# Unused products on TensorE between the routing steps of a two-layer hybrid decoder

## Chip, cores and metric

One core of one Trainium2 chip. The time is the device time of the core for one execution, in microseconds (us). A profiled execution gives the rows; its own time lies beside the times of the runs in the table below. TensorE's clock has two levels here, 1.2 and 2.4 GHz; the profile prints the granted clock as a share of the upper one, so 0.50 is 1.2 GHz and 1.00 is 2.4 GHz.

## What is computed

512 tokens of width 1024 pass through two layers. Layer 0 mixes tokens with a gated linear recurrence, layer 1 with causal differential attention; both also attend to a fixed memory, project out, and end in a mixture of experts. The change touches only the way from the output projection into the experts, which both layers have:

```python
h = h + jnp.concatenate([tok, mo], axis=-1) @ w_out[i]
h = h + hier_moe(rmsnorm(h, norm_ffn_g[i]), w_group[i], w_router[i], w_exp1[i], w_exp3[i], w_exp2[i])
...
g_idx = jnp.argmax(g_logits, axis=-1)            # one of 4 groups
top_v, top_i = lax.top_k(e_in, TOP_K_INNER)      # 2 of the 4 experts in it
hid = jax.nn.silu(a) * u * gates[:, :, None]     # 16 experts, 1024 -> 2 x 256 -> 1024
```

## The kernel before

The kernel is written engine by engine, with semaphores between the engines; each engine runs its own list of instructions in the order in which the code gives them. Tokens lie in four tiles of 128 rows. Every large float32 product is made of three products of high and low parts (high by high, high by low, low by high), in the number format fp32r; the small and exact ones, such as turning a tile against the identity, are plain float32.

From the output projection on, a layer goes like this.

- `output(L)` on TensorE (PE) makes the output products, turns the normed rows (`turn_tile_rows`), makes the 20 router logits of each tile (`logits`) and turns these back (`logits_back`). The last of these, for tile 3, ends PE's work ahead of the routing.
- `routing(L)` on VectorE (DVE) is a chain of some 25 small operations on the logits (lines 1232 to 1257): the best group, the two best experts, a selection matrix `sel`. Semaphore `r_sel` tells PE that it is there.
- `routing(L)` on PE (lines 1748 to 1753) then makes two rank products (lines 1750 and 1751: how many earlier tokens chose the same expert, and how many there are in a tile) in bank 5 of PSUM and raises `r_rank`. DVE, which meanwhile makes the gate weights (lines 1260 to 1266), copies them (line 1269) and works out a slot number for each token (lines 1270 to 1276).
- Slot lists: for each expert DVE compares the slot numbers with 0 to 127 (`hot_pair`, line 1287, two experts at a time, semaphore `r_hot`), PE multiplies the result with the token numbers (`slot_tokens`, four products of 2 columns, semaphore `r_idx`), and DVE turns two columns into row numbers for two experts (`row_numbers`, lines 1294 and 1295, semaphore `r_idxi`). `row_numbers` of a pair waits for both lists of the pair, and the next `hot_pair` stands behind it on DVE. Six experts (`AHEAD`) are listed before the first expert starts, so three pairs.
- GpSimd (POOL) gathers the tokens' rows from DRAM by these numbers (`gather`, line 526); the first two gathers need the first pair only, the next two the second pair.
- `experts_pe(L)` then runs the 16 experts. `turn(e)` turns the gathered rows (line 1762, eight products of 128 columns), ScalarE (ACT) copies the high part (line 939), DVE the low part (line 1318), `up(e)` makes 24 products of 512 columns (line 1800), and the down products (line 1522, eight records of 512 columns) and the turned hidden values (line 1776) of the neighbours follow.

`up(e)` reads the expert's weights in `up_hi` and `up_lo`. Of expert 0 the low part of the first half is made by DVE and the high part by ACT ahead of the norm of the same layer; semaphore `up_low[0]` counts it, and both stay as they are until `up(0)` is done. Bank 7 of PSUM holds the second half of tile 3's output and its turned rows; both are read before the logits of tile 3, and the next to write in it are the down products of the experts.

Of the kernel before, what the change touches and what calls it, by code (L numbers as in the profile page):

```python
# [20 lines left out]
P = 128  # L21
# [11 lines left out]
NE = NG * EPG  # L33
# [61 lines left out]
def build(nc, x, mem, units, experts, gate_w, vecs, router, diff_l, rel_bias, final_g, ffn_g, onehot, out):  # L95
    ctx = ExitStack()
    with ctx:
# [13 lines left out]
        def sem(name):  # L111
            return ctx.enter_context(nc.semaphore(name))
# [75 lines left out]
        def ab(i, n=1):  # L188
# [15 lines left out]
             for place in (expw[:, 1, 4 * D:5 * D], expw[:, 1, 5 * D:6 * D], xs_all[:, 8 * T:10 * T],  # L204
# [17 lines left out]
        up_lo = [[expw_part[:, 0, h * HALF:(h + 1) * HALF] for h in range(2)],  # L222
                 [expw_part[:, 1, h * HALF:(h + 1) * HALF] for h in range(2)],
                 [ring_lo[:, h, :] for h in range(2)]]
        up_hi = [[arena_part[:, 4 * D + h * HALF:4 * D + (h + 1) * HALF] for h in range(2)],
                 [ring_hi[:, h, :] for h in range(2)],
                 [ring_hi[:, 2, :], ring_lo[:, 2, :]]]
# [42 lines left out]
        def bank(i):  # L270
            return ps[:, i, :]
# [25 lines left out]
        up_high, up_low = sem("up_high"), [sem("up_low0"), sem("up_low1")]  # L297
# [1193 lines left out]
        def _(pe):  # L1491
            mm = nc.tensor.matmul
# [26 lines left out]
            def chain(dst, pairs):  # L1519
                pairs = list(pairs)  # L1520
                for k, (lhsT, rhs) in enumerate(pairs):
                    ins = mm(dst, lhsT, rhs, start=(k == 0), stop=(k == len(pairs) - 1))  # L1522
                return ins
# [28 lines left out]
            def logits_back(L, t):  # L1552

                pe.wait_ge(r_ltev, t + 1 + NT * L)
                ins = nc.tensor.transpose(bank(2 * t)[:, P:P + NG + NE], lgT[:, t * P:(t + 1) * P], ident[0:NG + NE, 0:NG + NE])
                if t == NT - 1:
                    ins.then_inc(r_lg, 1)
# [141 lines left out]
            def output(L):  # L1699
# [44 lines left out]
                logits(L, 3)  # L1744
                logits_back(L, 3)

            def routing(L):

                pe.wait_ge(r_sel, 1 + L)
                mm(bank(5)[:, 0:64], before[:, :], sel.rearrange("p t e -> p (t e)"), start=True, stop=True)  # L1750
                mm(bank(5)[:, 64:128], ones[:, :], sel.rearrange("p t e -> p (t e)"), start=True, stop=True).then_inc(r_rank, 1)
                for e in range(AHEAD):
                    slot_tokens(L, e, 2 * e)

            def slot_tokens(L, e, column):
                pe.wait_ge(r_hot, e + 1 + NE * L)
                chain(bank(3)[:, column:column + 2], ((onesl[e % 2][:, c, :], tok2[:, c, e, :]) for c in range(NT))
                      ).then_inc(r_idx, 1)
# [204 lines left out]
            memory_attention(0)  # L1963
            output(0)
            routing(0)
            experts_pe(0)
            pe.wait_ge(e_yev, NE - 1)
# [8 lines left out]
            diff_attention(project_b())  # L1976
            output(1)
            routing(1)
            experts_pe(1)
            overflow(1)  # L1980
# [85 lines left out]
```

## Time and profile before

| what | us |
| --- | --- |
| runs: median of 3 (lowest, highest) | 966.69 (966.21, 969.53) |
| profiled execution: its time | 966.59 |
| its span on the core | 964.9 |
| outside the span | 1.69 |
| PE busy, share of the span | 86% |
| mean granted clock of PE | 0.923 |

The span is cut into stretches by the profile's times, which count from the span's start. A row of the timeline has the start, the length, the engine and line, what is written and read, how many records are merged, and in brackets how long the engine stood idle before it and which operation ended that. Records of matmuls overlap, so what one costs is read from start to start. A row of the chain has start, length, and what the end of the kernel was waiting for at that time.

### The profile page before, as it was taken

What the parts mean: (1) busy time and instruction counts of PE and PEld (TensorE: products, weight loads), DVE (VectorE), ACT (ScalarE), POOL (GpSimd) and SP (SyncE); (2) the same over time, 40 slices, a digit from 0 to 9 for tenths busy, and PEclk for the clock granted to TensorE, in tenths of its full rate; (3) what the DMA queues carried; (4) which work ended last, traced back from release to release, by engine and by line L of the source; (5) the groups of instructions that cost most, each with busy time, mean ns of one, the idle gap of its engine ahead of it and who ended that gap; (6) DMA issues with size and microseconds to landing.
All of it is one profiled execution on the core that took longest, in us unless ns stands there. A gap on an engine that the chain in (4) does not pass through costs nothing.

```text
span 964.9 us, 10402 instructions
## 1 busy us (share of the span) xinstructions
PE 825.6 (86%) x3928; PEld 603.3 (63%) x3928; DVE 435.7 (45%) x650; ACT 470.7 (49%) x694; POOL 401.9 (42%) x258
## 2 busy tenths in 40 slices
PE   4899998899389999997699998867898499999970
PEld 3666665578267676665577896555676366776740
DVE  1667787723455554424600003745233545454416
ACT  4446767723156566533522224856633155665621
POOL 2410000260146766631324343775650347677532
PEclk9899999899699999999599999976999599999995
DMA  8222236011759999867125222000014469999826
GB/s 294 88 79 72 101 104 235 23 44 60 274 193 337 354 375 356 340 220 303 68 88 218 88 88 87 1 1 1 23 44 160 178 268 337 363 365 366 306 80 258
DMA packets 35667, 174.58 MB, mean 181 GB/s; under 512 B 8320, under 2 KB 10016, under 8 KB 19360
## 3 DMA queue, kind: packets, MB, share of 16 engines
q1 hardware_dynamic: 23600, 152.10, 42.5%
q0 software_dynamic: 9984, 19.13, 5.7%
q10 hardware_dynamic: 2032, 2.67, 0.8%
q8 instruction: 32, 0.52, 0.2%
q14 instruction: 19, 0.16, 0.1%
HBM read 164.82 MB, written 24.25 MB: 196 GB/s over the span
## 4 chain that ended last, share of the span: by engine, by line
PE 70%; ACT 7%; DVE 7%; POOL 5%; DMA 5%; issue 4%; SPq 0%; DVEq 0%; POOLq 0%; ACTq 0%; PEldq 0%
PE ps L1522 35%; PE ps L1800 19%; PE ps L1708 7%; DMA ring<-in_units 3%; PE ps L1762 3%; POOL ring_low L499 1%; PE ps L1535 1%; ACT ring_high L713 1%; DMA xs_all<-xs_rows,small 1%; PE ps L1910 1%; POOL hnT_low L505 1%; PE ps L1919 1%; PE ps L1776 1%; DMA arena<-expert_rows 1%; POOL hnT L595 1%
## 5 line engine op out<-in xcount | busy, mean ns | idle before, releaser
L499 POOL TENSOR_TENSOR ring_low<-ring,ring_high 128x2048 fp32r<-128x2048 f32 (+1 forms) x17 | 76.6, 4513 | 114.5 <-ACT ring_high L713 90.7
L1522 PE MATMUL ps<-expw,hnT 128*128 128x512 f32 x256 | 115.3, 593 | 0.6 <-ACT hnT L948 0.6
L1522 PE MATMUL ps<-expw_low,ring_high 128*96 128x512 f32 (+1 forms) x256 | 105.1, 410 | 7.5 <-issue 3.7
L1522 PE MATMUL ps<-expw_low,ring_low 128*96 128x512 f32 (+1 forms) x256 | 100.6, 393 | 0.0
L1522 PE MATMUL ps<-hnT_low,ring_high 128*96 128x512 f32 (+1 forms) x256 | 100.5, 392 | 0.0
L713 ACT ACTIVATE ring_high<-ring 128x2048 fp32r<-128x2048 f32 (+1 forms) x27 | 47.9, 1784 | 84.5 <-DMA ring<-in_units 84.5
L1800 PE MATMUL ps<-ring_high,arena_low 128*128 128x512 f32 x240 | 80.8, 405 | 2.8 <-DVE arena_low L1318 2.8
L537 POOL TENSOR_TENSOR expw_low<-expw,arena_low 128x2048 fp32r<-128x2048 f32 x12 | 61.8, 5153 | 37.2 <-ACT arena_low L693 37.2
L1522 PEld LDWEIGHTS ps<-expw,hnT 128*128 128x128 f32 x256 | 46.3, 190 | 47.4 <-issue 47.2
L1800 PE MATMUL ps<-expw_low,arena_low 128*128 128x512 f32 x176 | 70.7, 402 | 0.0
L1800 PE MATMUL ps<-arena_low 128*128 128x512 f32 x192 | 65.4, 413 | 4.7 <-DVE arena_low L1318 4.7
L537 POOL TENSOR_TENSOR ring_low<-ring,ring_low 128x2048 fp32r<-128x2048 f32 x10 | 48.6, 4865 | 37.3 <-ACT ring_low L693 37.3
L1522 PEld LDWEIGHTS ps<-expw_low,ring_high 128*96 128x96 f32 (+1 forms) x256 | 45.1, 176 | 28.7 <-issue 14.0
L537 POOL TENSOR_TENSOR expw_low<-expw,ring_high 128x2048 fp32r<-128x2048 f32 x10 | 48.6, 4865 | 32.9 <-ACT ring_high L693 32.9
L1427 DVE SCALAR_TENSOR_TENSOR expw<-ps,memT 128x512 f32<-128x512 f32 (+1 forms) x12 | 7.7, 643 | 115.6 <-PE ps L1910 110.6
L1099 DVE TENSOR_TENSOR expw_low<-expw,arena_low 128x2048 fp32r<-128x2048 f32 x12 | 33.0, 2746 | 59.5 <-ACT arena_low L693 59.5
L518 POOL TENSOR_TENSOR small<-small 128x1 f32<-128x1 f32 x22 | 16.0, 728 | 100.4 <-DVE small L1110 100.4
L1800 PEld LDWEIGHTS ps<-ring_high,arena_low 128*128 128x128 f32 x240 | 45.8, 191 | 14.3 <-DVE arena_low L1318 3.3
L1522 PEld LDWEIGHTS ps<-hnT_low,ring_high 128*96 128x96 f32 (+1 forms) x256 | 45.2, 177 | 14.7 <-issue 2.1
L939 ACT ACTIVATE arena_low<-ps 128x1024 fp32r<-128x1024 f32 x32 | 32.7, 1023 | 44.3 <-PE ps L1762 44.3
L1522 PEld LDWEIGHTS ps<-expw_low,ring_low 128*96 128x96 f32 (+1 forms) x256 | 45.0, 176 | 14.1
L526 POOL DMA_INDIRECT xs_all<-xs_rows,small x32 | 36.0, 1127 | 42.4 <-DVE small L1295 37.0
(270 smaller groups left out, 1886.6 us busy)
## 6 DMA issues: line engine op xcount, KB each, us to landing
expw<-in_experts SPq DMA_DIRECT2D x76, 1024.0 KB, 9.7
ring<-in_units SPq DMA_DIRECT2D x31, 1024.0 KB, 4.8
ring<-in_experts SPq DMA_DIRECT2D x20, 1024.0 KB, 9.6
arena<-expert_rows SPq DMA_DIRECT2D x16, 512.0 KB, 7.2
xs_rows<-arena SPq DMA_DIRECT2D x8, 512.0 KB, 12.0
h<-in_x SPq DMA_DIRECT2D x4, 512.0 KB, 10.3
out<-xs_all SPq DMA_DIRECT2D x4, 512.0 KB, 2.6
bias_rows<-hnT ACTq DMA_DIRECT2D x6, 192.0 KB, 6.2
```

Of the source, the lines that this page charges most:

```text
L499: pool.tensor_tensor(part(ring_lo, n), part(ring, n), part(ring_hi, n).bitcast(F32), ALU.subtract).then_inc(unit_lo, 1)
L505: pool.tensor_tensor(hn_lo[:, :, cols], hnT[:, :, cols], hn_hi[:, :, cols].bitcast(F32), ALU.subtract).then_inc(rows_lo, 1)
L518: pool.tensor_tensor(rstd[:, t:t + 1], msq[:, t:t + 1], mhalf[:, 0:1], ALU.pow).then_inc(n_rs, 1)
L526: pool.indirect_dma_start(xg[e % NT], None, xs_d, bass.IndirectOffsetOnAxis(ap=idxi[:, e:e + 1], axis=0), bounds_check=T - 1, oob_is_err=F ...
L537: pool.tensor_tensor(up_lo[e % SLOTS][1], up_raw[e % SLOTS][1], up_hi[e % SLOTS][1].bitcast(F32), ALU.subtract).then_inc(up_low[1], 1)
L713: act.activation(part(ring_hi, n), part(ring, n), ACT.Copy).then_inc(unit_hi, 1)
L939: act.activation(xgT_hi, ps[:, 0:2, :].rearrange("p b (k t) -> p (b k) t", k=KC // 2), ACT.Copy).then_inc(x_hi, 1)
L1099: dve.tensor_tensor(up_lo[e % SLOTS][0], up_raw[e % SLOTS][0], up_hi[e % SLOTS][0].bitcast(F32), ALU.subtract).then_inc(up_low[0], 1)
L1522: ins = mm(dst, lhsT, rhs, start=(k == 0), stop=(k == len(pairs) - 1))
L1708: ins = mm(bank(2 * t + b), lhsT, rhs, start=(j == 0 and k == 0), stop=(j == chunks - 1 and k == 2))
L1762: ins = nc.tensor.transpose(ps[:, k // 4, (k % 4) * P:(k % 4 + 1) * P], xg[s][:, k * P:(k + 1) * P], ident[:, :])
L1800: ins = mm(bank(4 + e % 2), lhsT, rhs, start=(n == 0), stop=(n == len(pairs) - 1))
```

## The change

PE gets unused products at two places in `routing(L)`, in both layers: ten behind the last logits, ahead of the wait for `r_sel`, and two behind each of the six slot lists. Each multiplies 128 columns of expert 0's high weights with 512 columns of its low weights, writes to bank 7, and signals nothing; nobody reads the result. Each group waits for `up_low[0]` of expert 0. The other engines' instructions are the same and in the same order.

```diff
+            def keep_running(L, count):
+
+                pe.wait_ge(up_low[0], 1 + NE * L)
+                for n in range(count):
+                    mm(bank(7), up_hi[0][0][:, 0:P], up_lo[0][0][:, 0:512], start=True, stop=True)
+
             def routing(L):
 
+                keep_running(L, 10)
                 pe.wait_ge(r_sel, 1 + L)
                 mm(bank(5)[:, 0:64], before[:, :], sel.rearrange("p t e -> p (t e)"), start=True, stop=True)
                 mm(bank(5)[:, 64:128], ones[:, :], sel.rearrange("p t e -> p (t e)"), start=True, stop=True).then_inc(r_rank, 1)
                 for e in range(AHEAD):
                     slot_tokens(L, e, 2 * e)
+                    keep_running(L, 2)
```

## Rows read from the trace of the kernel before

**Rows 1.** The page: the span, and the chain's shares by engine.

```profile
span 964.9 us, 10402 instructions
...
PE 70%; ACT 7%; DVE 7%; POOL 5%; DMA 5%; issue 4%; SPq 0%; DVEq 0%; POOLq 0%; ACTq 0%; PEldq 0%
```

**Rows 2.** Timeline of PE, layer 0, from the last logits to the second pair.

```profile
246.14 0.23 PE L1555 MATMUL ps<-ident,kvq 20*128 20x20 f32 x1 [0.36 <-ACT kvq L673]
251.72 0.69 PE L1750 MATMUL ps<-arena,before 128*128 128x64 f32 x2 [5.34 <-DVE arena L1256]
...
255.74 0.27 PE L1522 MATMUL ps<-tok,xs_all 128*128 128x2 f16 x4 [2.91 <-DVE xs_all L1287]
256.34 0.27 PE L1522 MATMUL ps<-tok,xs_all 128*128 128x2 f16 x4 [0.33 <-DVE xs_all L1287]
257.65 0.27 PE L1522 MATMUL ps<-tok,xs_all 128*128 128x2 f16 x4 [1.05 <-DVE xs_all L1287]
```

**Rows 3.** The chain of waits, layer 0, from the ranks to the third expert.

```profile
252.71 0.16 DVE small L1266
...
252.94 0.24 DVE arena L1269
...
256.65 0.17 DVE small L1294
...
257.93 4.63 DMA xs_all<-xs_rows,small
...
262.61 1.98 PE ps L1762 x8
...
266.94 7.20 PE ps L1800 x24
...
287.92 5.46 PE ps L1800 x24
```

**Rows 4.** The chain of waits, layer 1, the first two experts.

```profile
762.23 1.98 PE ps L1762 x8
...
766.57 8.19 PE ps L1800 x24
774.76 0.89 PE ps L1762 x8
...
778.01 7.33 PE ps L1800 x24
```

**Rows 5.** Stretches: length, busy by engine (count), granted clock (PEclk), DMA share, GB/s.

```profile
246.37:249.60 3.23, 0.01 (x1) 0.00 (x0) 2.74 (x18) 0.22 (x1) 0.00 (x0) 1.00 1.01 415
249.60:255.74 6.14, 1.11 (x5) 0.93 (x5) 5.39 (x33) 0.21 (x1) 0.00 (x0) 0.50 1.02 411
255.74:262.61 6.87, 1.61 (x25) 1.12 (x25) 3.90 (x11) 0.00 (x0) 3.76 (x4) 0.50 0.31 90
...
274.14:277.38 3.24, 1.31 (x10) 0.83 (x8) 2.12 (x4) 1.72 (x3) 1.08 (x2) 1.00 0.66 200
659.20:672.85 13.65, 10.95 (x43) 6.99 (x41) 4.92 (x12) 8.75 (x34) 8.68 (x13) 0.50 0.01 1
778.01:782.08 4.07, 4.07 (x11) 3.20 (x12) 3.34 (x3) 2.72 (x2) 1.26 (x1) 0.58 1.02 419
```

**Rows 6.** Timeline of PE, layer 0: products of 512 columns in the first experts.

```profile
266.94 0.80 PE L1800 MATMUL ps<-arena_low 128*128 128x512 f32 x1 [2.37 <-DVE arena_low L1318]
267.54 0.63 PE L1800 MATMUL ps<-expw_low,arena_low 128*128 128x512 f32 x1
267.96 1.05 PE L1800 MATMUL ps<-arena_low 128*128 128x512 f32 x2
...
270.78 0.40 PE L1800 MATMUL ps<-expw_low,arena_low 128*128 128x512 f32 x1
271.01 0.62 PE L1800 MATMUL ps<-arena_low 128*128 128x512 f32 x2
...
284.10 3.60 PE L1522 MATMUL ps<-expw,hnT 128*128 128x512 f32 x8
```

## The prediction, made before the changed kernel ran

> **What bounds the kernel now.** I read the page first: the chain that ended last is PE for 70% of the span, other engines filling in where stages meet [rows 1]. So a change on PE's path can move the end, and the question is which of PE's waits end on the added products. Next I read PE's timeline in layer 0 around the routing [rows 2]. The reader is to see four stops: 5.34 us until the selection is there, 2.91 us until the first hot matrix, then a list of 0.27 us every 0.60 and 1.31 us in turn (starts 255.74, 256.34, 257.65; three such pairs, 1.91 apart). Then the chain of waits [rows 3]: through these stops it runs on DVE, not on PE. It touches PE once, in the second list of the first pair, because the row numbers at 256.65 need both lists; from there it goes over the gather (257.93, 4.63 us) to the turn of expert 0's rows at 262.61, the high and low parts on ACT and DVE, and the first expert's products at 266.94. From then on one expert follows another on PE, so what moves 262.61 or shortens what comes behind it moves the end by as much. Layer 1 has the same chain [rows 4].
>
> Last I read the granted clock of these stretches [rows 5]. It is at 1.00 (2.4 GHz) up to 249.60, that is for 3.23 us after the last logits with PE almost idle, then 0.50 (1.2 GHz) through ranks and lists. The turn of expert 0 runs at that level, 1.98 us against 0.89 for the next turn in layer 1 [rows 3, 4], and so does the start of the first expert: 7.20 us in layer 0 and 8.19 in layer 1, where the third expert takes 5.46. That is what the slow clock costs here: 1.09 us twice for the turns, 1.74 and 2.73 us for the first experts, 6.65 us together. In layer 1 the second expert is slow again (7.33 us).
>
> **The parts of the change.**
>
> *Price of one unused product.* It has the operands, shape and format of the product at 267.54. Start to start this takes 0.42 us at 1.2 GHz and 0.23 us at 2.4 GHz (270.78 to 271.01), and 0.60 us where PE had stood before it (266.94 to 267.54) [rows 6].
>
> *Ten behind the logits.* They start at 246.4, at the upper clock, and take 10 x 0.23 = 2.3 us; had the clock already fallen, 0.60 + 9 x 0.42 = 4.4 us. Both fit in the 5.34 us in which PE waits for DVE's selection [rows 2], so they cost nothing; if that cover were gone, they would cost 2.3 to 4.4 us a layer. Their wait was satisfied before the layer's norm. They could help if they held the clock for the ranks, but DVE's own work runs to 252.87 and its copy of the ranks starts at 252.94 [rows 3]: 0.07 us at most, taken as nothing. They cannot hold it longer: they end at about 248.7, PE then stands 3.0 us, makes the ranks (1.1 us) and stands 2.9 us more, and in the kernel before 3.23 us of standing were enough for the clock to fall [rows 5]. So I take the lists to start at 1.2 GHz, as now.
>
> *Two behind each list.* The first list starts at 255.74 as before. The second, ready at 256.34, now stands behind two products. The list takes up to 0.27 us, the two products 2 x 0.42, so it starts at 255.74 + 0.27 + 0.84 = 256.85, later by 0.51 us. Bounds: if the products hide the first list altogether, 0.24; if the first of them pays the price of a start, 0.27 + 0.60 + 0.42 gives 0.69; at 2.4 GHz throughout, 0.13. I take 0.51, since PE does not stand between list and product. The row numbers, the first gather and the turn follow by the same amount: +0.51 us in each layer.
>
> That this delay exists hangs on the order of PE's products; nothing in the rows shows a product overtaking one that was issued ahead of it. The Trainium skill, TensorE: Matmul & The Clock Gate, Part 3 (The mechanism), says that products start and end strictly in program order, while only weight loads may be pulled ahead. By that rule the delay is paid; were a list able to pass the unused products, this term would be nothing and the sum 966.6.
>
> *The later pairs.* A pair starts 1.31 us after the second list of the pair before, by DVE's loop [rows 2]. With 1.11 us for a list and its two products the lists start at 255.74, 256.85, 258.16, 259.27, 260.58 and 261.69, and PE is free at 262.80. The rows of expert 0 are there at 262.61 + 0.51 = 263.12. So the later ten products cost nothing, with 0.3 us to spare. The second pair's row numbers are late by some 1.0 us, but its gathers are issued behind the first pair's, for rows that are turned two experts later.
>
> *The clock.* Whether lists with products between them bring the clock back is what no row shows. PE is busy for most of 7.1 us there, 12 x 0.42 = 5.0 us of it with unused products, with stops between. Nearest is a stretch of the attention in layer 1 in which PE was busy for 10.95 of 13.65 us and stayed at 0.50 all the while [rows 5]. I take it that the clock stays, so that turn and first expert cost what they cost now.
>
> *Sum.* 966.59 (the profiled execution; span 964.9, and 0.1 below the median of the runs) + 2 x 0.51 = **967.6 us**. A measurement of this kernel tells some 0.5% (4.8 us) from no change; this is 0.1%, so I forecast no change.
>
> **The rivals.**
>
> *A. The clock rises among the lists and holds for the turn, not for the expert.* Then each turn costs 0.89 instead of 1.98 and the first pair's delay is still paid: 966.59 + 1.02 - 2.18 = 965.4. For it: PE is far busier there than before (1.61 of 6.87 us now [rows 5]). Against it: the attention stretch. After the turn PE stands until ACT and DVE have the high and low parts, 2.35 us, which the clock need not survive: in layer 0 it lived through a stretch with PE busy for 1.31 of 3.24 us, in layer 1 the same place brought it down for most of the next 4 us [rows 5].
>
> *B. The clock also holds into the first experts.* Then all of 6.65 us is won and 1.02 paid: 961.0, faster by 0.6%. It decides if PE is at 2.4 GHz both at 263.1 and at 267. The Trainium skill, TensorE: Matmul & The Clock Gate, Part 1 (What's actually happening), says that the slow clock is the default and that activity releases it. By that rule extra products are worth making, and the time would come out nearer to this rival; the trace agrees that unbroken work in the first experts brings the clock back, but shows no broken stretch like this one. The stop of 2.35 us and the one before the turn speak against.
>
> *C. The unused products are dearer, and PE becomes the last to be ready for the turn.* Its place is 263.1, where PE's list loop meets the gathered rows. The loop takes over once an unused product costs over some 0.47 us. A plain float32 product of 512 columns costs twice: 3.44 us for the eight records, 0.43 each at 2.4 GHz [rows 6], so 0.86 at 1.2 GHz. At that price a list with two takes 1.99 us, six end at 267.68 instead of 262.61: +5.1 a layer, 976.7, slower by 1%. Against it: same operands and format as the product at 267.54.
>
> Beside these, executions differ. Where the clock falls and rises again differs already between two layers of one execution: 7.20 against 8.19 us in the first expert, and 7.33 against 5.46 in a second one [rows 3, 4]. That widens each of these cases by some 1 to 2 us; the three runs span 3.3 us.
>
> **How the numbers follow.** The forecast gets 0.66, A 0.24, B 0.06, C 0.04. Within 0.5% lie the forecast and A: 0.90; faster by more is B, 0.06; slower by more is C, 0.04. The range holds the forecast with its dear bound (2 x 0.18 more: 968.0) and A with 965.4, widened by the executions' own spread, 1.0 below and 2.0 above: 964.4 to 970.0. B and C are left out.
>
> **What would show it.** Right: the ten products end by 249, ranks and DVE's copy stand where they stood, the second list starts some 0.5 us later after the first, the first gather and the turn too, the clock stays at 0.50 from before the lists until within the first expert, and the turns still take 1.98 us. Wrong: turns of 0.9 us (A), a first expert of 5.5 us (B), PE's turn starting well after the gather landed (C), or a second list that starts 0.6 us after the first, as now (the products were passed, or cost nothing).

## The result, and the profile after

| | median us (lowest, highest), runs | ratio to before, 95% interval |
| --- | --- | --- |
| before, measured beside it | 967.56 (965.39, 969.95), 20 | |
| the change | 965.55 (963.30, 967.73), 20 | 0.9978 [0.9969, 0.9987] |

The change made the kernel faster by 0.22%, some 2.1 us: a small gain, but clear of noise. The forecast was 967.6, a little slower than before, with "no change" as the verdict; the time lies within the range, but the sign was wrong, and 20 runs of each tell it. The profiled execution of the changed kernel took 963.97 us with a span of 962.2 us.

The timeline of PE in layer 0, which answers to [rows 2]; the unused products are line 1751, the turn of expert 0 is line 1770:

```profile
246.04 0.23 PE L1555 MATMUL ps<-ident,kvq 20*128 20x20 f32 x1 [0.36 <-ACT kvq L673]
246.20 2.56 PE L1751 MATMUL ps<-expw_low,arena_low 128*128 128x512 f32 x10
251.62 0.44 PE L1757 MATMUL ps<-arena,before 128*128 128x64 f32 x2 [2.86 <-DVE arena L1256]
...
255.62 0.27 PE L1522 MATMUL ps<-tok,xs_all 128*128 128x2 f16 x4 [3.33 <-DVE xs_all L1287]
255.74 1.20 PE L1751 MATMUL ps<-expw_low,arena_low 128*128 128x512 f32 x2
256.75 0.31 PE L1522 MATMUL ps<-tok,xs_all 128*128 128x2 f16 x4
256.92 1.20 PE L1751 MATMUL ps<-expw_low,arena_low 128*128 128x512 f32 x2
258.10 0.27 PE L1522 MATMUL ps<-tok,xs_all 128*128 128x2 f16 x4
...
261.89 1.20 PE L1751 MATMUL ps<-expw_low,arena_low 128*128 128x512 f32 x2
262.89 1.18 PE L1770 MATMUL ps<-ident,xs_all 128*128 128x128 f32 x8
```

The ten products lie within DVE's selection chain, as forecast. The second list starts 1.13 us behind the first instead of 0.60, so the delay of the first pair is there: 0.53 us. But the turn takes 1.18 us, not 1.98, and it stands right behind the last unused products, with which it overlaps. The chain of waits in layer 0, then in layer 1, which answers to [rows 3] and [rows 4] (line 1808 is an expert's up products):

```profile
266.44 7.34 PE ps L1808 x24
...
277.03 5.76 PE ps L1808 x24
...
756.77 0.17 DVE small L1294
...
758.02 4.28 DMA xs_all<-xs_rows,small
762.35 1.11 PE ps L1770 x8
...
765.81 5.76 PE ps L1808 x24
...
774.82 7.33 PE ps L1808 x24
```

In layer 1 the whole first expert runs fast, 5.76 us instead of 8.19; in layer 0 it is as slow as it was. The stretches say why; the columns are those of [rows 5], and the granted clock is the third number from the right:

```profile
246.20:248.76 2.56, 2.56 (x11) 1.80 (x10) 2.14 (x14) 0.21 (x1) 0.00 (x0) 1.00 1.01 411
248.76:252.94 4.18, 0.66 (x4) 0.52 (x4) 3.63 (x27) 0.21 (x1) 0.00 (x0) 1.00 1.04 433
...
255.62:262.89 7.27, 7.27 (x36) 3.88 (x37) 3.89 (x11) 0.00 (x0) 3.72 (x3) 0.50 0.27 86
262.89:264.11 1.22, 1.18 (x9) 0.94 (x8) 0.00 (x0) 0.00 (x1) 0.99 (x1) 0.88 0.47 131
264.11:266.44 2.33, 0.00 (x0) 0.00 (x1) 1.23 (x1) 2.33 (x2) 0.00 (x0) 1.00 0.49 181
266.44:270.00 3.56, 3.56 (x9) 2.80 (x10) 2.29 (x1) 2.29 (x2) 1.19 (x1) 0.52 0.07 28
...
755.30:761.52 6.22, 6.22 (x33) 3.25 (x34) 3.58 (x9) 0.00 (x0) 2.89 (x3) 0.50 0.24 80
761.52:765.81 4.29, 1.85 (x15) 1.18 (x15) 1.54 (x3) 2.33 (x2) 1.87 (x2) 1.00 0.45 125
```

The clock fell later (252.94 instead of 249.60), was at 0.50 when the lists began, as forecast, and came back at the end of the lists: within the turn in layer 0, at 761.52 in layer 1. In layer 0 it went down again just as the first expert began; in layer 1 it stayed up.

### The profile page after: what moved, and what is told of

The parts are those of the page before. It is cut to its first block, busy times and chain, and to the rows that moved or that the text cites. A ratio compares the mean times of both kernels' runs of the same rounds, so it can differ in the third digit from the quotient of the medians.

```text
span 962.2 us, 10490 instructions
## 1 busy us (share of the span) xinstructions
PE 837.3 (87%) x3972; PEld 608.9 (63%) x3972; DVE 435.7 (45%) x650; ACT 470.7 (49%) x694; POOL 401.9 (42%) x258
## 4 chain that ended last, share of the span: by engine, by line
PE 70%; ACT 8%; DVE 7%; POOL 6%; DMA 5%; issue 4%; SPq 0%; DVEq 0%; ACTq 0%; POOLq 0%; PEldq 0%
PE ps L1522 34%; PE ps L1808 19%; PE ps L1708 7%; DMA ring<-in_units 4%; PE ps L1770 3%; POOL ring_low L499 2%; ACT ring_high L713 1%; PE ps L1535 1%; PE ps L1751 1%; PE ps L1918 1%; POOL hnT_low L505 1%; DMA arena<-expert_rows 1%; PE ps L1927 1%; PE ps L1784 1%; POOL hnT L595 1%
```

## The experiments

Each edit is against the changed kernel. "Turn" is the turn of expert 0; all but the two further profiles of the change were timed in several rounds beside the kernel before, on the same chip.

**Ten behind the logits alone.** What did the two places contribute?

```diff
                     slot_tokens(L, e, 2 * e)
-                    keep_running(L, 2)
```

> Only the ten products behind the logits, none behind the lists. Theory L (the products behind the lists bring the clock back for the turn of expert 0): as before the change, 966 to 968 us, turns of 1.98 us at a granted clock of 0.50, second list 0.60 us behind the first. Theory T (the ten do it, because the clock falls at 253 instead of 249.6): the gain of 2 us stays, about 965.5. Theory C (the gain is chance in where the clock falls and rises): no sure difference to the changed kernel or to before.

Measured: 967.0 us, ratio 0.9994 [0.9982, 1.0007], as before. The clock fell at 253.3 in layer 0, late as in the changed kernel, and it bought nothing: the lists start 0.60 apart, the turns take 1.97 us, the first experts 7.41 and 8.29. The interval just overlaps with the change's (0.9982 to 0.9987); together with the next run, which keeps the gain without the ten, it rules theory T out.

**Lists alone.**

```diff
-                keep_running(L, 10)
```

> Only the two products behind each list, without the ten. Theory L: as the changed kernel, about 965.5 us, turns of some 1.0 us in one or both layers, second list 1.1 us behind the first. Theory T: as before or 1 us slower, 967 to 968.5, since the delay of the first pair stays and the clock does not. Theory C: no sure difference to either.

Measured: 965.58 us, ratio 0.9983 [0.9971, 0.9994], the changed kernel's time. In the profile the turn of layer 1 takes 1.42 us, that of layer 0 still 1.97. So the products behind the lists do it, and not in every layer.

**Small products behind the lists.** The two behind each list have 32 columns instead of 512.

```diff
-                    mm(bank(7), up_hi[0][0][:, 0:P], up_lo[0][0][:, 0:512], start=True, stop=True)
+                    mm(bank(7)[:, 0:columns], up_hi[e][0][:, 0:P], up_lo[e][0][:, 0:columns], start=True, stop=True)
...
-                    keep_running(L, 2)
+                    keep_running(L, 2, columns=32)
```

> The ten as in the change, and two products behind each list of 32 columns in place of 512: the same number of instructions and waits, a sixteenth of the work. Theory L: the clock stays at 0.50 through the lists, turns of 1.98 us, second list at most 0.2 us late, 966.5 to 968 us. If the mere number of products counted and not their work, the turns would take 1.0 us and the time would be 964.5 to 965.5. Theory T: 965.5.

Measured: 967.24 us, ratio 1.0001 [0.9990, 1.0012]. The timeline of PE in layer 0 of this kernel:

```profile
254.87 0.27 PE L1522 MATMUL ps<-tok,xs_all 128*128 128x2 f16 x4 [3.33 <-DVE xs_all L1287]
255.00 0.59 PE L1751 MATMUL ps<-expw_low,arena_low 128*128 128x32 f32 x2
255.48 0.27 PE L1522 MATMUL ps<-tok,xs_all 128*128 128x2 f16 x4
...
261.63 1.97 PE L1770 MATMUL ps<-ident,xs_all 128*128 128x128 f32 x8 [1.61 <-DMA xs_all<-xs_rows,small]
```

The second list is 0.61 us behind the first, so there is no delay, and the turn is slow: neither the price nor the gain. So here it is the work of the products that brings the clock back, not their number. The Trainium skill, TensorE: Matmul & The Clock Gate, Part 1 (What's actually happening), has activity release the throttle; the rows of this kernel and the changed one agree, 1.97 us against 1.18 for the same turn.

**Four behind each pair** instead of two behind each list: nothing stands between the two lists of a pair.

```diff
                     slot_tokens(L, e, 2 * e)
-                    keep_running(L, 2)
+                    if e % 2 == 1:
+                        keep_running(L, 4)
```

> The ten as in the change, and four products behind each second list instead of two behind each: nothing stands between the two lists of a pair. Theory L with a price for the delay of the first pair: row numbers of the first pair at the time of before, first gather 0.3 to 0.5 us earlier than in the changed kernel, turns of 1.0 us where the clock has risen, 964.5 to 965.2 us. If the delay costs nothing (the gather is not what the turn waits for), 965.5 as the changed kernel.

Measured: 963.52 us, ratio 0.9955 [0.9940, 0.9970], below what was expected; the intervals of this kernel and the change just touch. Its timeline of PE in layer 0:

```profile
255.48 0.27 PE L1522 MATMUL ps<-tok,xs_all 128*128 128x2 f16 x4 [3.33 <-DVE xs_all L1287]
256.09 0.26 PE L1522 MATMUL ps<-tok,xs_all 128*128 128x2 f16 x4 [0.34 <-DVE xs_all L1287]
256.21 2.05 PE L1751 MATMUL ps<-expw_low,arena_low 128*128 128x512 f32 x4
...
260.25 1.17 PE L1751 MATMUL ps<-expw_low,arena_low 128*128 128x512 f32 x4
262.45 1.09 PE L1771 MATMUL ps<-ident,xs_all 128*128 128x128 f32 x8 [1.04 <-DMA xs_all<-xs_rows,small]
```

The first pair is 0.61 us apart again, four products take 2.05 us after the first pair and 1.17 after the third, so the clock came back among the lists, and PE waits for the gathered rows once more, before the turn.

**Nothing behind the first list**, to tell the delay from the density of the work.

```diff
-                    keep_running(L, 2)
+                    if e > 0:
+                        keep_running(L, 2)
```

> As the change, but nothing behind the first list, so that the second list starts 0.60 us after the first again and the other ten products of the lists stay. If the delay of the first pair is what the kernel with four behind each pair won (theory D): first gather and turn 0.3 to 0.4 us earlier in each layer, 964.7 us, clock and turns as in the changed kernel. If it won by denser work, which brings the clock back earlier (theory E), 965.5 as the changed kernel, since two products fewer make the lists no denser.

Measured: 966.7 us (962.08 to 969.31), ratio 0.9990 [0.9974, 1.0005]. Theory D's time, 964.7 us, is not reached, but its mechanism is there: the pair is 0.60 apart, and the turn starts 6.70 and 6.71 us after the first list instead of 7.27. What is missing is the clock: it was back in neither layer, with turns of 1.93 and 1.97 us and first experts of 8.45 and 8.22. So the run does not decide on D. The interval reaches the changed kernel's ratio, so of theory E it shows only that one profile lost the clock.

**Three behind each list.**

```diff
-                    keep_running(L, 2)
+                    keep_running(L, 3)
```

> The change with three products behind each list instead of two. If the changed kernel's lists are only just dense enough, so that the clock comes back in some executions and not in others (theory E): here it comes back in both layers of every profile, turns of 1.0 to 1.2 us, and what comes back earlier pays for the dearer delay of the first pair (0.4 us more a layer): 964 to 965.5 us. If density is not the point, only the delay grows: 966 to 967 us.

Measured: 964.88 us, ratio 0.9976 [0.9959, 0.9993], not to be told from the change. Turns of 1.04 and 1.09 us, and a turn that starts 7.90 and 7.84 us after the first list: what the clock gives in the turn, the longer list loop takes.

**The change twice more, for its profile.**

> The changed kernel once more, for its profile alone. Theory E: in some layers the clock is back by the turn (about 1.0 to 1.4 us) and in some not (1.75 to 1.98 us); of four layers seen with two products behind each list it was back in three.

> The changed kernel a third time, for its profile alone; as the run before it in this list.

Measured: 964.93 us with turns of 1.28 and 1.34 us, and 965.57 us with turns of 1.97 and 1.49. The stretches of layer 0 in the latter are a case that went as forecast, the lists (first row) as busy as above and the clock still down in the turn and the stop behind it:

```profile
254.88:262.19 7.31, 7.31 (x36) 3.79 (x36) 3.90 (x11) 0.00 (x0) 3.72 (x3) 0.50 0.31 96
262.19:264.16 1.97, 1.97 (x9) 1.57 (x8) 0.00 (x0) 0.00 (x0) 0.99 (x1) 0.50 0.40 119
264.16:266.53 2.37, 0.00 (x1) 0.00 (x0) 1.22 (x1) 2.33 (x2) 0.00 (x0) 0.50 0.44 171
```

**Six behind the turn alone**, nothing behind logits and lists.

```diff
-                keep_running(L, 10)
...
-                    keep_running(L, 2)
...
                 turn(0)
+                keep_running(L, 6)
```

> Nothing behind logits and lists, only six products behind the turn of expert 0. If what counts is that TensorE works from the turn into the first expert, wherever the clock was in the lists: turns of 1.98 us, the first expert's slow part shorter by 2 to 4 us of slow time, 1 to 2 us a layer, 963 to 965 us. If the clock has to be back before the turn, 967 to 967.5 us, as before.

Measured: 961.7 us, ratio 0.9948 [0.9928, 0.9967], better than expected and better than the change, with fewer products. The profile is that of the fastest of its six executions, 959.16 us; three took 963.3 us or more. Its timeline of PE and two of its stretches, layer 0 (line 1768 is the turn, 1806 the first expert), then its chain in layer 1:

```profile
261.46 1.97 PE L1768 MATMUL ps<-ident,xs_all 128*128 128x128 f32 x8 [2.09 <-DMA xs_all<-xs_rows,small]
263.08 2.35 PE L1751 MATMUL ps<-expw_low,arena_low 128*128 128x512 f32 x6
265.80 0.50 PE L1806 MATMUL ps<-arena_low 128*128 128x512 f32 x1 [0.37 <-DVE arena_low L1318]
```

```profile
261.46:264.64 3.18, 3.18 (x12) 2.89 (x13) 0.12 (x1) 1.18 (x2) 0.99 (x1) 0.50 0.46 151
264.64:265.80 1.16, 0.79 (x5) 0.32 (x3) 1.10 (x1) 1.16 (x1) 0.00 (x0) 1.00 0.35 145
```

```profile
758.20 1.97 PE ps L1768 x8
760.16 2.56 PE ps L1751 x6
762.73 1.44 PE ps L1806 x5
```

The turn is as slow as before, but behind turn and products both first experts run fast (5.74 and 5.77 us). In layer 0 the clock is back at 264.64, while ACT and DVE make the high and low parts, and the products end within the stop. In layer 1 the clock was still at 0.50 when they ended, at 762.73; DVE had the low part at 762.49, so there they held up the first expert by some 0.2 us.

**Holding the clock**: four behind each pair and six behind the turn; then also four behind the hidden values of expert 0, on expert 1's weights (`e=1`); then also more ahead of the lists.

```diff
                 turn(0)
+                keep_running(L, 6)
...
                     turn_h(e)
+                    if e == 0:
+                        keep_running(L, 4, e=1)
```

```diff
-                keep_running(L, 10)
+                keep_running(L, 18)
...
+                keep_running(L, 8)
                 for e in range(AHEAD):
                     slot_tokens(L, e, 2 * e)
-                    keep_running(L, 2)
+                    if e % 2 == 1:
+                        keep_running(L, 4 if e < AHEAD - 1 else 8)
```

> Four behind each pair, and six more behind the turn of expert 0, while ACT and DVE make its high and low parts. Theory L: the clock that has come back in the lists now lives through that stop in most executions; the first expert takes 5.5 to 5.8 us instead of 7.4, 960 us. If it falls nevertheless, the six take 2.6 us and fill the stop of 2.4: first expert 7.4, 963.5 to 964.

> As the kernel before it in this list, and four more behind the turned hidden values of expert 0, while the parts of expert 1 are made, on weights of expert 1. If the slow start of the second expert (7.3 us instead of 5.7 in most stretches seen) is the same stop in another place: both first experts 5.5 to 5.8 us, 957.5 us. If not, as the kernel with six behind the turn.

> As the last one, and 18 instead of ten behind the logits, eight behind the ranks and eight instead of four behind the last pair, so that TensorE stands nowhere for more than 1.5 us between logits and first expert. Theory L: the clock stays at 1.00 from the logits into the experts; turns 1.0 us, experts 5.5 to 5.7; since the lists were not waited for by anyone else, this adds little to holding from the lists on: 956.5 to 957.5 us. If the clock does not depend on what was made before the lists, the same time as the kernel before it; if the ten behind the logits were useless because they were too few, some more than 1 us is won.

Measured: 961.83 us, ratio 0.9949 [0.9936, 0.9962]; 958.16 us, 0.9913 [0.9900, 0.9926]; 957.1 us, 0.9904 [0.9889, 0.9919]. The first falls short of the 960 expected: its profile, one of its two fastest executions, has both experts at 5.7 to 5.8 us in both layers, but five of its seven executions took 961.2 us or more. With the products ahead of the second expert this spread is gone. The third does not hold the clock throughout, against what was expected of it; its stretches in layer 0, the first from the logits into the lists:

```profile
246.50:256.75 10.25, 7.41 (x39) 5.57 (x40) 8.71 (x51) 0.42 (x2) 0.00 (x0) 1.00 1.00 403
256.75:260.17 3.42, 3.42 (x16) 2.21 (x15) 2.93 (x8) 0.00 (x0) 1.84 (x2) 0.50 0.14 26
260.17:266.11 5.94, 4.93 (x32) 3.50 (x31) 1.70 (x4) 2.34 (x2) 2.43 (x3) 1.00 0.43 143
```

The clock went down among the lists and was back before the turn, so the extra work ahead of the lists won nothing that can be told from the kernel before it: the two intervals overlap.

## Why the prediction was wrong

The table has, for layer 0 and layer 1 of one profiled execution each, the time from the start of the first list to the start of the turn and the length of the turn, as the timeline has them, and the lengths of first and second expert on the chain (us). The chain counts a turn only from the end of what it overlaps with, and so up to 0.2 us shorter. "Lists only" and the three profiles of the change have two products of 512 columns behind each list: eight layers.

| kernel | first list to turn | turn | first expert | second expert |
| --- | --- | --- | --- | --- |
| before | 6.87, 6.65 | 1.97, 1.97 | 7.20, 8.19 | 5.75, 7.33 |
| ten only | 6.68, 6.57 | 1.97, 1.97 | 7.41, 8.29 | 5.74, 7.37 |
| small in lists | 6.76, 6.81 | 1.97, 1.97 | 8.56, 7.96 | 7.34, 7.36 |
| the change | 7.27, 7.05 | 1.18, 1.09 | 7.34, 5.76 | 5.76, 7.33 |
| lists only | 7.46, 7.27 | 1.97, 1.42 | 8.11, 7.38 | 7.36, 7.32 |
| the change, second profile | 7.27, 7.27 | 1.28, 1.34 | 7.36, 7.33 | 7.25, 7.34 |
| the change, third profile | 7.31, 7.27 | 1.97, 1.49 | 8.24, 7.34 | 7.34, 7.33 |
| none behind the first list | 6.70, 6.71 | 1.93, 1.97 | 8.45, 8.22 | 7.33, 7.34 |
| three behind each list | 7.90, 7.84 | 1.04, 1.09 | 7.37, 7.35 | 7.36, 5.75 |
| four behind each pair | 6.97, 6.91 | 1.09, 1.09 | 7.35, 7.36 | 7.33, 7.34 |
| six behind the turn only | 6.78, 6.57 | 1.97, 1.97 | 5.74, 5.77 | 7.35, 5.73 |

- *What bounds the kernel*: right. What moved the turn or shortened what lies behind it moved the end.
- *Ten behind the logits cost nothing and win nothing*: right, shown by the ten alone. They do hold the clock for the ranks in some layers, and DVE does not wait for that.
- *Delay of the first pair, +0.51 us a layer*: right in mechanism, and in size partly by luck. The second list is 0.53 us late; from first list to turn it is 7.27 us on average over the eight layers with two behind each list and 6.69 over the four of before and the ten alone, +0.58. That lists never pass the products agrees with the order of products in the Trainium skill, TensorE: Matmul & The Clock Gate, Part 3 (The mechanism). The parts of its sum were not right: the first list costs 0.12 us from start to start, not 0.27, and the two products behind it 1.01, not 0.84. Three behind a list take 1.43 us, four behind a pair 1.86, which is 0.60 for the first and 0.42 for each further one. So the price of a start, which the prediction took only as a bound, is paid, and the shorter list makes up for it.
- *The later ten cost nothing, with 0.3 us to spare*: the spare was not there. PE was to be free 7.06 us after the first list, and in layer 0 of the profile the turn starts at 7.27, 1.00 us behind the start of the last two products, as a next list would; the same 7.27 stands in five of the eight layers. In layer 1 of the profile the products end at 762.28, and the gathered rows land at 762.30. Rival C's place was reached, at next to no price.
- *The clock stays at 1.2 GHz through the lists and the turn*: this is the step that failed. It carried a term of zero. In six of the eight layers with two behind each list the clock came back by the time of the turn or within it, and the turn took 1.09 to 1.49 us; in two it went as forecast, 1.97. I had taken the attention's stretch of [rows 5], busy for 10.95 of 13.65 us and slow throughout, as the nearest row. It was the nearest in busy time only: products of 128 and 256 columns, with PE standing in between, against products of 512 columns in lists that PE's records fill without a stop, 7.27 of 7.27 us in layer 0. Which of these differences counts is not shown. The rows of the first experts in layer 0 and 1, with the same product in them, were nearer in kind, and there the clock does come back.
- *What the clock gives*: over the eight layers the turn averages 1.47 us, so 0.50 less than 1.97, which does not quite pay for the delay of 0.58. A turn with the clock up from its start takes 1.04 to 1.09 us here, so some 0.9 is the most that a turn can give, not the 1.09 that the prediction took from a row of the chain. The first expert averages 7.36 us against 7.94 in the six layers of before, ten alone and small products, so 0.58 less: it was 8.11 and 8.24 where the clock had not come back, else 5.76 to 7.38. All of that lies in layer 1 (6.95 against 8.15); in layer 0 it is 7.76 against 7.72. That is rival A with a part of B. That A's time, 965.4, lies by the measured 965.55 is in part luck: A takes 1.2 us off the one execution of 966.59, where the runs give 2.1 off a median of 967.56, and it has 1.09 us a layer for the turn, which gave 0.50, and nothing for the first expert.
- *Not closed*: two layers of +0.58 - 0.50 - 0.58 make -1.0 us, the measured gain is 2.1; the second expert, on average 0.3 us a layer slower in these profiles, would make it less. Other stages differ by more than that from profile to profile: from the third expert of layer 0 to the last logits of layer 1, where no edit adds anything, it took 458.1 us in the profiles of before, ten alone and the change, and 454.9 to 455.5 in those of small products, lists only and the two further ones of the change. So a dozen layers don't fix terms of half a microsecond, and whether a part of the gain arises in such a stage is open. That the gain comes from the work of the products behind the lists is shown (ten alone and small products: none; lists alone: all of it); how it divides between turn, first expert and the rest is not.

The change also sits in the wrong place for its own aim. The gain of holding the clock lies in the first two experts, and the stop that loses it is the one between the turn and the first expert. Six products there, alone, win 5 us where the 22 a layer of the change win 2, and they held up PE's next work in one of the profile's two layers only, by some 0.2 us. The version with products behind pairs, turn and hidden values takes 0.9% less than the kernel before and, by the two ratios, some 0.65% less than the change.

## What to carry to other kernels

Filler work on TensorE is a trade with two prices to be read: whom it delays (here the second list came 0.53 us late behind it, so put nothing between two steps that another engine waits for together), and where the clock is worth something (here the dense stage behind the stop more than the turn ahead of it). Put it in the last stop ahead of the dense stage, sized to end within it even at the slow clock; the six here were a little too many for that in layer 1. When adding up what it costs, count the first product behind a list at the price of a start, 0.60 us here, and allow for PE's own loop beside the other engine's wait. And when costing the clock, compare with rows of the same kind of product, not with rows of the same busy time.

## What the runs showed that I had not expected

- With six fp32r products of 512 columns behind a turn of 1.97 us at 0.50, the clock was at 1.00 from 264.64 in layer 0, before the first expert, and in layer 1 within the first 0.3 us of it; the lists with two such products each, busy without a stop for 7.3 us, left it down in two of eight layers until within the first expert.
- The clock can go down right after PE has stopped standing: in layer 0 of the changed kernel it was at 1.00 through the stop to 266.44 and at 0.52 on average from there to 270.00, so that the first expert still took 7.34 us.
- With products nearly everywhere between logits and first expert (busy 7.41 of 10.25 us), it still went down for the lists.
